# Block-causal mask of the attention scores: from a rank-one matmul on TensorE to memsets of VectorE in PSUM

### Which function is being tuned?

```python
def diff_attn_block(q, k, v, lam, mask):
    s = jnp.einsum('bqhcd,bkhcd->bhcqk', q, k) * (ATT_DQK ** -0.5)
    if mask is not None:
        s = jnp.where(mask, s, -jnp.inf)
    p = jax.nn.softmax(s, axis=-1)
    a = p[:, :, 0] - lam * p[:, :, 1]
    return jnp.einsum('bhqk,bkhd->bqhd', a, v)

# prompt: query blocks i of Q_BLOCK = 128 rows, CHUNK = 64
q_chunk = (i * Q_BLOCK + jnp.arange(Q_BLOCK)) // CHUNK
mask = key_chunk[None, :] <= q_chunk[:, None]
```

### What does the change do?

The mask matmul and its two bf16 operands are dropped; the low-part matmul now ends each accumulation group. In maxima, VectorE writes -1e30 into the masked quarter of the four diagonal blocks in PSUM (64 partitions x 64 each), waits for its own last memset, and then takes the maxima. This is done in each half of each of the 8 heads. The four GpSimd memsets that set up the bf16 operands go, and two counters follow.

```diff
--- before.py
+++ after.py
@@ -78,11 +78,11 @@
 S_ALL = S_LQ + 4 * DQK
 
 ACT_LINKS = 6
-N_CONSTS = 23
+N_CONSTS = 19
 BETWEEN = (4, 9, 13)
 GATE_LO = 64
 GATE_SLOT = 3
-DVE_LINKS = 21
+DVE_LINKS = 23
 
 
 A11, A12, A21, A22 = range(4)
@@ -121,7 +121,7 @@
 
 
 def build(nc, xT, wstream, wpairs, smalls, kcT, vc, c0, yT, k_out, v_out, st_out, m_out, conv_out):
-    f32, f32r, bf16 = mybir.dt.float32, mybir.dt.float32r, mybir.dt.bfloat16
+    f32, f32r = mybir.dt.float32, mybir.dt.float32r
     ALU, ACT, AX = mybir.AluOpType, mybir.ActivationFunctionType, mybir.AxisListType
     ctx = ExitStack()
     with ctx:
@@ -261,7 +261,6 @@
             s_max, s_sum, s_inv = sa("s_max", [64, 1]), sa("s_sum", [64, 1]), sa("s_inv", [64, 1])
             blk_r = sa("blk_r", [P, P], f32r)
             causal = sa("causal", [P, P])
-            late_row, early_q = sa("late_row", [P, P], bf16), sa("early_q", [P, P], bf16)
             g_col, ws_col = sa("g_col", [P, NCH + 1, HEADS]), sa("ws_col", [P, NCH + 1, HEADS])
             conv_sb = sa("conv_sb", [P, 2 * HEADS, 2, PAD])
             qn8, an8, lam4, neg_lam, lam_sel = (sa("qn8", [P, 1]), sa("an8", [P, 1]), sa("lam4", [P, 4]),
@@ -446,8 +445,6 @@
                 const(nc.gpsimd.memset(kw_tok[:, NCH, :], 0.0))
                 const(nc.gpsimd.memset(v_aug[:, NCH, 0:DK], 0.0))
                 const(nc.gpsimd.memset(causal[:], 0.0))
-                const(nc.gpsimd.memset(early_q[:], 0.0))
-                const(nc.gpsimd.memset(late_row[:], 0.0))
                 const(nc.gpsimd.memset(q_s[:], 0.0))
                 const(nc.gpsimd.memset(mk_u[:, 0:PAD], 0.0))
                 const(nc.gpsimd.memset(mq_u[:, 0:PAD], 0.0))
@@ -462,8 +459,6 @@
                 const(nc.gpsimd.memset(blk_r[64:128, 0:64].bitcast(f32), 0.0))
                 const(nc.gpsimd.affine_select(out=causal[:], in_=causal[:], compare_op=ALU.is_ge, fill=BIG,
                                               base=0, pattern=[[1, P]], channel_multiplier=-1))
-                const(nc.gpsimd.memset(early_q[0:1, 0:64], 1.0))
-                const(nc.gpsimd.memset(late_row[0:1, 64:128], -BIG))
                 assert n[0] == N_CONSTS, n
 
                 def dma_after_waits(dst, src, done):
@@ -672,9 +667,7 @@
 
                                 nc.tensor.matmul(pp[:, i, 0:n], q_hi[:, m, i * P:(i + 1) * P], k_split[:, m, 0:n],
                                                  start=True, stop=False, skip_group_check=True)
-                                nc.tensor.matmul(pp[:, i, 0:n], q_lo[:, m, i * P:(i + 1) * P], k_split[:, m, 0:n],
-                                                 start=False, stop=False, skip_group_check=True)
-                                last = nc.tensor.matmul(pp[:, i, w - P:w], early_q[:], late_row[:],
+                                last = nc.tensor.matmul(pp[:, i, 0:n], q_lo[:, m, i * P:(i + 1) * P], k_split[:, m, 0:n],
                                                         start=False, stop=True, skip_group_check=True)
                             last.then_inc(scores_done, 1)
                         return piece
@@ -1525,6 +1518,10 @@
 
                     def maxima(m):
                         dve.wait_ge(scores_done, (p * 2 + (m + 1)).v)
+                        for i in range(NCH):
+                            w = (i + 1) * P
+                            last = nc.vector.memset(pp[0:64, i, w - 64:w], -BIG)
+                        own(last)
                         for i in range(NCH):
                             last = nc.vector.tensor_reduce(neg_max[:, m, i:i + 1], pp[:, i, 0:(i + 1) * P], axis=AX.X,
                                                            op=ALU.max, negate=True)
```

### Where does the old version spend its time?

The page is one execution under the profiler, slowest core; times in us unless marked ns, Lnnn a source line. Parts: engine busy times, 40 slices in busy tenths (PEclk is TensorE's granted clock), DMA queues, the critical chain, the costliest instruction groups (busy, mean ns, idle before and its releaser), DMA issues.

```text
span 2452.7 us, 48706 instructions
## 1 busy us (share of the span) xinstructions
PE 2412.0 (98%) x18930; PEld 2378.1 (97%) x18930; DVE 1772.9 (72%) x2514; ACT 1086.7 (44%) x1717; POOL 347.5 (14%) x412
## 2 busy tenths in 40 slices
PE   8999999999999999969999999999899999999999
PEld 8999999999999999969999999999899999999999
DVE  7466565665656664478888888888888888888887
ACT  5445354453534443354434444444544444444443
POOL 0100000000000100212222222222311101111110
PEclk9999999999999999989999999999999999999999
DMA  5323323233333423324444444444755555555554
GB/s 180 119 81 116 102 83 102 91 107 91 94 104 89 156 89 124 109 75 143 150 150 150 150 142 134 140 144 144 273 159 165 170 177 178 178 172 175 161 166 123
DMA packets 116113, 334.71 MB, mean 136 GB/s; under 512 B 13048, under 2 KB 20856, under 8 KB 116000
## 3 DMA queue, kind: packets, MB, share of 16 engines
q1 hardware_dynamic: 88928, 224.24, 27.6%
q0 software_dynamic: 26208, 106.60, 15.1%
q10 hardware_dynamic: 864, 2.38, 0.3%
HBM read 274.07 MB, written 59.09 MB: 136 GB/s over the span
## 4 chain that ended last, share of the span: by engine, by line
PE 95%; DVE 2%; issue 1%; ACT 1%; DMA 1%; SPq 0%; DVEq 0%; ACTq 0%
PE psum L617 35%; PE psum L854 18%; PE psum L858 18%; PE psum L856 18%; PE psum L775 1%; PE psum L642 1%; DVE forms_lo L1752 1%; PE psum L701 1%; PE psum L715 1%; PE psum L744 1%; PE psum L673 1%; DVE wp_lo L1685 1%; PE psum L657 0%; PE psum L675 0%; DMA form_raw<-hidden_forms 0%
## 5 line engine op out<-in xcount | busy, mean ns | idle before, releaser
L854 PE MATMUL psum<-forms_hi,wp_hi 128*128 128x272 f32 x3584 | 1044.1, 291 | 31.5 <-DVE forms_lo L1752 17.2
L858 PE MATMUL psum<-forms_hi,wp_lo 128*128 128x272 f32 x3584 | 1041.4, 291 | 0.0
L856 PE MATMUL psum<-forms_lo,wp_hi 128*128 128x272 f32 x3584 | 1036.2, 289 | 0.0
L854 PEld LDWEIGHTS psum<-forms_hi,wp_hi 128*128 128x128 f32 x3584 | 679.0, 189 | 34.0 <-issue 29.2
L856 PEld LDWEIGHTS psum<-forms_lo,wp_hi 128*128 128x128 f32 x3584 | 680.2, 190 | 0.0
L858 PEld LDWEIGHTS psum<-forms_hi,wp_lo 128*128 128x128 f32 x3584 | 678.7, 189 | 0.0
L1150 ACT ACTIVATE wp_hi<-ws 128x1024 fp32r<-128x1024 f32 x256 | 271.6, 1061 | 633.9 <-DVE ws L1702 299.8
L617 PE MATMUL psum<-act_hi,w_hi 128*128 128x272 f32 x2272 | 475.5, 291 | 0.0
L617 PE MATMUL psum<-act_lo,w_hi 128*128 128x272 f32 x2272 | 469.3, 288 | 0.0
L617 PE MATMUL psum<-act_hi,w_lo 128*128 128x272 f32 x2272 | 468.8, 288 | 0.0
L1685 DVE TENSOR_TENSOR wp_lo<-ws,wp_hi 128x1024 fp32r<-128x1024 f32 x256 | 314.6, 1229 | 96.1 <-ACT wp_hi L1150 94.8
(11 more groups left out here) (319 smaller groups left out, 2183.1 us busy)
## 6 DMA issues: line engine op xcount, KB each, us to landing
wa<-in_wpairs SPq DMA_DIRECT2D x252, 512.0 KB, 4.4
w_raw<-in_wstream SPq DMA_DIRECT2D x291, 256.0 KB, 2.7
hidden_forms<-hid POOLq DMA_DIRECT2D x32, 952.0 KB, 4.2
hid<-hidden_forms POOLq DMA_DIRECT2D x31, 952.0 KB, 6.8
out_yT<-cbuf POOLq DMA_DIRECT2D x62, 272.0 KB, 4.4
form_raw<-hidden_forms SPq DMA_DIRECT2D x7, 1088.0 KB, 10.0
res<-in_xT POOLq DMA_DIRECT2D x16, 272.0 KB, 4.1
kc_sb<-in_kcT POOLq DMA_DIRECT2D x8, 512.0 KB, 4.5
```

The costliest lines, as they stand in the source:

```text
L854: nc.tensor.matmul(bank, wp_hi[:, w, s], form_hi(i)[:, k, :], start=i < 3 and k == 0, stop=False, skip_group_check=True)
L856: nc.tensor.matmul(bank, wp_hi[:, w, s], form_lo(i)[:, k, :], start=False, stop=False, skip_group_check=True)
L858: last = nc.tensor.matmul(bank, wp_lo[:, w, s], form_hi(i)[:, k, :], start=False, stop=k == HALF - 1, skip_group_check=True)
```

### How long did it take before?

| quantity | value |
|---|---|
| time, median of 3 runs | 2453.81 us (2453.43 to 2454.01) |
| the profiled execution, its own time | 2454.27 us |
| its span | 2452.7 us |
| mean granted TensorE clock | 0.994 |
| PE busy | 2412.0 us (98%) |
| PEld (weight loads) busy | 2378.1 us (97%) |
| VectorE (DVE) busy | 1772.9 us (72%) |
| ScalarE (ACT) busy | 1086.7 us (44%) |
| GpSimd (POOL) busy | 347.5 us (14%) |
| chain that ended last | PE 95%, DVE 2%, issue 1%, ACT 1%, DMA 1% |
| mask matmul, L677 | 64 matmuls, 14.7 us busy, mean 230 ns |
| row maxima, L1529 | 64 instructions on DVE, 282 to 681 ns |

### What was predicted before the run?

The prediction took TensorE to bound the kernel where the change acts: 2453.8 - 7.7 (mask matmuls removed) + 0.2 (stall) = 2446.3 us, range 2444.8 to 2449.0.

### Did it help?

The edit hardly moved the run time (-0.29%).

| | before | after |
|---|---|---|
| time, median of 8 runs | 2453.97 us (2453.42 to 2456.48) | 2447.02 us (2445.80 to 2448.60) |
| the profiled execution, its own time | 2454.27 us | 2448.24 us |
| its span | 2452.7 us | 2446.7 us |

The ratio is 0.9971, 95% interval 0.996 to 0.9982: 6.95 us faster, where 7.5 had been forecast.

The account below looks back on a forecast made before the run.

Parts of the forecast that it names:

- The price of a mask matmul: On TensorE's stream in the scores: each mask matmul costs 0.04 + 0.08 = 0.12 us, the 0.08 being an exposed weight load.
- the 7.7 of the sum: On TensorE: removing 64 mask matmuls at 0.12 us each saves 7.7 us, all on the path.
- The memsets: On VectorE before the maxima: four memsets per half and a wait for itself take 0.7 to 0.8 us, an estimate.
- The slack: Second half, from attention weights ready to the transposes that need them: 0.8 us, just enough; first half: 1.9 us.
- the small stall: TensorE waiting for VectorE: 0 to 0.1 us per head, 0 to 1 us in all, entered as 0.2 us.

### Why was the prediction right, and what it missed?

The main cause of the 6.95 us is on TensorE: each of the 64 bf16 mask matmuls took 0.13 us of its stream, and TensorE is the bound through all the heads. With neither mask matmul nor memsets the kernel took 2447.23 us, the same as the changed kernel's 2447.02; with the memsets added and the mask matmuls kept it took 2454.40, the same as before (2454.38).

**The price of a mask matmul.** The prediction took 0.12 us: 0.04 from the start of the mask matmul to the next one, and 0.08 by which that next one was longer than its twin, because its weights were not loaded yet. The distance between the second scores of two heads was 104.64 us before and is 103.60 after; shared among the eight mask matmuls of a head this is 1.04 / 8 = 0.13 us, 8.3 us in all instead of the 7.7 of the sum. The mechanism, a short matmul that cannot hide the weight load behind it, held as far as it was tested: with a mask matmul of 240 columns instead of 128 a head took 104.62 us, no more, where a cost by columns would have given 104.94. In the trace of the kernel before, TensorE loads no weights for 0.16 us while the low-part matmul of 384 columns ahead streams, and for 0.28 us under the one of 512; the load of the next f32 weights starts only with the mask matmul, and the load after it 0.12 us later. The Trainium skill, page "TensorE: Matmul & The Clock Gate", section "LDWEIGHTS (loading the stationary operand)", puts a weight load at its columns divided by 1.2 in ns, an estimate of 107 ns for 128 columns; the trace has 0.12 us from one f32 load to the next, near it. That the load is what is paid is read from the trace, as no run changed a load; nor is it shown why the mask's own load did not start earlier.

**The memsets.** The prediction put the four and their wait at 0.7 to 0.8 us, from a reciprocal of 0.17 us. They took 0.37: one alone lasts 112 ns, but four in a row take 0.33, since they overlap. That term was twice too large.

**The slack.** Between the end of the product that gives the attention weights and the transposes that read them, the prediction had 0.8 us in the second half, and expected a stall of 0 to 0.1 us per head. In the changed kernel 0.24 us are left. With the mask matmul gone and no memsets it is 0.70, so the memsets took 0.46 of the loss and the shorter scores 0.11: the transposes come 0.52 us earlier after the start of the scores, but the row maxima only 0.41 (1.53 us instead of 1.94), as the scores now end before VectorE is done with a weight split. The stall was 0.10 us in head 0 and none later, where the sum had 0.2. So the small stall came out right partly by luck: the memsets were cheaper than assumed, and the slack that the prediction took from the kernel before was shortened by the change itself. Had the memsets taken 0.75 us, as assumed, the transposes would have waited some 0.2 us in each head, about 1.5 us in all (an estimate: 0.38 us more against the 0.24 that were left, and the 0.05 us that waiting transposes start behind the end of the product). How near the edge lay was shown by four sets of memsets per half instead of one: TensorE waited 1.02 us for VectorE in each head, and the kernel took 2458.37 us, slower than the kernel before by 0.14%. The busy share of VectorE, 73%, tells nothing of this.

**What was not foreseen: 1.3 us lost outside the scores.** The heads alone would give 8.3 us, the medians differ by 6.95. The forecast of 7.5 came near because the gain in the heads was put too low and these losses were not in the sum; that is luck too. In the profiled pair the account is: 8.3 gained in the heads, 0.4 lost in the start-up, 0.1 in head 0, so the MLP's first product starts 7.7 us earlier (1049.16 instead of 1056.90 us); then 1.7 lost in the MLP, which leaves the 6.0 us between the spans.

The start-up: TensorE's first matmul starts at 6.2 us in both, and the matmuls come 0.23 us apart at first and 0.13 later. The slow pace lasts until 10.4 us before and until 11.6 after, which accounts for about the 0.4 us; the granted clock is recorded as 1.00 throughout. One stretch, first of the kernel before, then of the one after (us; busy times of the engines with their instructions, then the granted clock, DMA share and GB/s):

```profile
10.00:12.00 2.00, 2.00 (x16) 2.00 (x16) 1.26 (x3) 1.23 (x3) 0.00 (x0) 1.00 1.03 413
```

```profile
10.00:12.00 2.00, 2.00 (x13) 2.00 (x12) 1.23 (x3) 1.17 (x2) 0.00 (x0) 1.00 1.05 418
```

The MLP has the same instructions in both. Half of its loss follows the last idle gap of its first step. TensorE resumes at 1092.54 us before and at 1084.79 after, both 35.6 us after the MLP's first product and after a pause of 4.20 us, and from there to the reload of the MLP's inputs (1740.95 and 1734.12 us) it takes 648.4 and 649.3 us. Stretches of 2 us behind that gap, first of the kernel before, then of the one after:

```profile
1092.00:1094.00 2.00, 1.46 (x6) 1.49 (x7) 1.93 (x5) 0.00 (x0) 0.00 (x0) 0.58 0.00 0
1094.00:1096.00 2.00, 2.00 (x12) 2.00 (x11) 2.00 (x4) 0.00 (x0) 0.00 (x0) 0.56 0.00 0
1096.00:1098.00 2.00, 2.00 (x18) 2.00 (x18) 1.84 (x4) 0.83 (x1) 0.00 (x0) 1.00 0.03 8
```

```profile
1084.00:1086.00 2.00, 1.21 (x5) 1.24 (x6) 1.93 (x5) 0.00 (x0) 0.00 (x0) 0.50 0.00 0
1086.00:1088.00 2.00, 2.00 (x11) 2.00 (x10) 2.00 (x3) 0.00 (x0) 0.00 (x0) 0.50 0.00 0
1088.00:1090.00 2.00, 2.00 (x11) 2.00 (x10) 1.39 (x2) 0.57 (x1) 0.00 (x0) 0.50 0.00 0
1090.00:1092.00 2.00, 2.00 (x17) 2.00 (x17) 1.51 (x3) 1.55 (x2) 0.00 (x0) 0.97 0.00 0
```

After the gap TensorE's clock is at its lower level, 1.2 GHz (a granted clock of 0.50), for some 3 us in the kernel before and over 5 in the one after, and 11 or 12 matmuls fall in 2 us instead of 18. The first 10 us from the restart on, again before and after:

```profile
1092.54:1102.54 10.00, 10.00 (x68) 10.00 (x69) 9.11 (x13) 4.25 (x7) 0.00 (x0) 0.84 0.09 16
```

```profile
1084.79:1094.79 10.00, 10.00 (x61) 10.00 (x61) 8.52 (x12) 3.44 (x5) 0.00 (x0) 0.73 0.00 0
```

One minus the granted clock, times the 10 us, gives 1.6 us of full-clock time lost before and 2.7 after; the difference, 1.1, is near the 0.9 us. The other 0.8 us are lost after the reload, and their cause is open: around the idle gaps between the MLP's two parts (700 to 740 us after its first product) the granted clock is 0.87 in both kernels.

Whether these losses stand in every execution is open too. The six traced kernels fall into two groups: in the three without mask matmuls the slow pace of the start-up lasts until 11.6, 11.0 and 11.9 us, the granted clock of the 10 us behind the gap is 0.73, 0.75 and 0.76, and the MLP takes 1397.5, 1396.5 and 1397.2 us; in the three with them it is 10.4, 10.0 and 10.4 us, a clock of 0.84, 0.85 and 0.83, and 1395.8, 1395.2 and 1395.4 us. But that is one execution of each, and the executions of one kernel lie 2.8 us and more apart (2445.80 to 2448.60 us for the changed kernel, 2453.19 to 2459.90 for the one before). Why the clock rose later is not shown; it did so with four sets of memsets too, where the MLP started later than in the kernel before (1060.18 us) and not earlier.

### What carries over to other kernels?

Price a short matmul by the distance between the starts of its neighbours, with and without it, not by its own columns: here a bf16 matmul of 128 or of 240 columns between f32 matmuls cost 0.12 to 0.13 us, about the 0.12 us that the trace shows from one f32 weight load to the next. Work can be moved to an engine off the path as long as it fits the slack at the place where its result is awaited; read that slack on both sides of the wait, and count that the change itself may shorten it: here the shorter scores alone took it from 0.81 to 0.70 us, and memsets of 0.37 us took it on to 0.24. A gain of some microseconds can be off by one or two at the end, as here 6.95 us were left of 8.3, when TensorE stays at a slow pace for longer at the start or behind idle gaps elsewhere.

### What did the runs show of the hardware?

- A memset of VectorE into PSUM, 64 partitions x 64 f32, takes 112 ns alone, and in a row of four each starts about 74 ns after the one before (the four take 0.33 us).
- The distance between the recorded starts of two pipelined matmuls, and the recorded length of the second, cannot be read as stream and exposed load: with the mask's stream nearly doubled, they stayed at 0.04 and 0.42 us.
- With the same instructions after the same pause of 4.20 us in the MLP's first step, TensorE stayed at 1.2 GHz for about 3 us in one kernel and over 5 us in another, with a cost of about 1 us.
- In the first microseconds of the kernel the matmuls come 0.23 us apart, the pace that they have at a granted clock of 0.50 in the MLP, although the granted clock is recorded as 1.00 there.
